# Queries and keys of the stick-breaking heads stored as two rounded parts by the first product

### What is the reference?

```python
h = _rmsnorm(x, g_in[l])
proj = h @ w_in[l]
q_sb, k_sb, v_sb, u_c, b_c, c_c, q_mem, gate = jnp.split(proj, SPLIT_POINTS, axis=-1)
y_sb = _stick_breaking_attention(
    q_sb.reshape(b, t, SB_HEADS, HEAD_DIM),
    k_sb.reshape(b, t, SB_HEADS, HEAD_DIM),
    v_sb.reshape(b, t, SB_HEADS, HEAD_DIM)).reshape(b, t, SB_WIDTH)
# A[t,s] = sigmoid(z_ts) * prod_{s<j<t} (1 - sigmoid(z_tj)), s < t
...
m = _rmsnorm(mem, g_mem[l])
mk, mv = jnp.split(m @ w_mem_kv[l], 2, axis=-1)
```

### What does the change do?

The first product now stores queries and keys as two parts in two DRAM tensors: ScalarE rounds a finished tile, VectorE subtracts, and both parts are stored; queries and keys are no longer stored unsplit. The stick-breaking stage loads parts in place of raw values and splits nothing. The parts of the first two heads, and the first two tiles of v, are loaded in the memory branch, behind the gains of its norm: 12 loads of 256 KB and two of 512 KB. In the norm helper the loads of its argument `ahead` move behind those of the gains. Semaphore and buffer declarations are left out below.

```diff
@@ -361,8 +361,6 @@
             if src_dram is not None:
                 for c in range(KC):
                     sp.dma_start(src[:, c, :], src_dram[c]).then_inc(src_loaded[c], 16)
-            for tile, rows, ahead_loaded in ahead:
-                sp.dma_start(tile, rows).then_inc(ahead_loaded, 16)
             if g_vecs:
                 for c, v in enumerate(g_vecs):
                     if v.shape[0] == P:
@@ -371,6 +369,8 @@
                         for b in range(2):
                             sp.dma_start(gain[64 * b:64 * b + 64, c:c + 1],
                                          v.rearrange("(p o) -> p o", o=1)).then_inc(gain_loaded, 16)
+            for tile, rows, ahead_loaded in ahead:
+                sp.dma_start(tile, rows).then_inc(ahead_loaded, 16)
             if store_dram is not None:
                 done = len(halves) * KC
                 sp.wait_ge(shifted if shift_cols is not None else scaled, done)
...
@@ -968,6 +973,16 @@
                 act.wait_ge(copied[s], i * NH + 2 * NH)
                 act.dma_start(out_dram[ds(col0(i, s, m, False), m), :], out_sb[s][0:m, :]).then_inc(out_free[s], 16)
 
+            def round_and_store(i, s):
+                act.wait_ge(part_free[s], i * 32 + 32)
+                for h in range(NH):
+                    act.wait_ge(copied[s], i * NH + (NH + h + 1))
+                    nc.scalar.activation(parts[0][s][:, at(h)], out_sb[s][:, at(h)], ACT.Copy).then_inc(part_hi_ready[s], 1)
+                act.wait_ge(part_hi_ready[s], i * NH + NH)
+                act.dma_start(parts_dram[0][ds(col0(i, s, P, False), P), :], parts[0][s][:, :].bitcast(F32)).then_inc(part_free[s], 16)
+                act.wait_ge(part_lo_ready[s], i * NH + NH)
+                act.dma_start(parts_dram[1][ds(col0(i, s, P, False), P), :], parts[1][s][:, :].bitcast(F32)).then_inc(part_free[s], 16)
+
             def gate_and_store(i, s):
                 for h in range(NH):
                     act.wait_ge(copied[s], i * NH + (NH + h + 1))
...
-            if gate_pair > 0:
-                with act.Fori(0, gate_pair) as i:
+            if part_pairs:
+                with act.Fori(0, part_pairs) as i:
+                    for s in range(2):
+                        round_and_store(i, s)
...
@@ -1079,6 +1102,14 @@
                 for h in range(NH):
                     dve.wait_ge(acc_ready[s], i * NH + (h + 1))
                     tt(out_sb[s][0:m, at(h)], acc[s][h][0:m, :], inv[h][0:m, :], ALU.mult).then_inc(copied[s], 1)
+
+            def part_out(i, s):
+                scale_out(i, s)
+                dve.wait_ge(part_free[s], i * 32 + 32)
+                for h in range(NH):
+                    dve.wait_ge(part_hi_ready[s], i * NH + (h + 1))
+                    tt(parts[1][s][:, at(h)], out_sb[s][:, at(h)], parts[0][s][:, at(h)].bitcast(F32),
+                       ALU.subtract).then_inc(part_lo_ready[s], 1)
...
@@ -1110,7 +1141,12 @@
             if double:
                 second_norm(1)
             dve.wait_ge(inv_ready, 2)
-            with dve.Fori(1, gate_pair + 1) as i:
+            if part_pairs:
+                with dve.Fori(1, part_pairs + 1) as i:
+                    for s in range(2):
+                        split(i, s)
+                        part_out(i - 1, s)
...
@@ -1735,7 +1771,18 @@
                         split(j, g)
 
 
-def stick_phase(nc, name, ident, neg_future, qT, kT, vT, y, spare, n_heads):
+def first_heads(tiles, q_parts, k_parts, vT):
+
+    out = []
+    for hd in range(2):
+        rows = slice(64 * hd, 64 * hd + 64)
+        for r in range(2):
+            half = slice(64 * r, 64 * r + 64)
+            out += [(tiles[2 * n + hd][half, :].bitcast(F32), part[rows, :]) for n, part in enumerate((q_parts[r], k_parts[0], k_parts[1]))]
+    return out + [(tiles[6 + c], vT[c * P:(c + 1) * P, :]) for c in range(2)]
+
+
+def stick_phase(nc, name, ident, neg_future, q_parts, k_parts, vT, y, first, first_loaded, n_heads):
 
 
 
...
 
     with Phase(nc, name) as ph:
-        q_raw, k_raw = ([spare[:, 4 * n + 2 * b:4 * n + 2 * b + 2, :].rearrange("p a t -> p (a t)") for b in range(2)] for n in range(2))
         take = [y[:, NQ // 2 + b, :] for b in range(SIG)]
-        q_two, k_hi, k_lo = ([ph.sb(f"{n}{b}", [P, T], F32R) for b in range(HEADS)] for n in ("q_two", "k_hi", "k_lo"))
-        v_raw = [ph.sb(f"v_raw{b}", [P, T]) for b in range(2)]
...
@@ -1794,47 +1841,22 @@
         @block.sync
         def _(sp):
             def load(hd):
-                b = hd % 2
-                if hd in (2, 3):
-                    sp.wait_ge(split_done, 2 * (hd - 1))
-                elif hd >= 4:
-                    sp.wait_ge(pool_split, 4 * (hd - 3))
+                b = hd % HEADS
+                if hd >= HEADS:
+                    sp.wait_ge(piece_ready, pieces_to[PER * (hd // 2 - 1)])
                 for r in range(2):
-                    sp.dma_start(k_raw[b][64 * r:64 * r + 64, :], kT[hd * 64:hd * 64 + 64, :]).then_inc(k_loaded[b], 16)
-                for r in range(2):
-                    sp.dma_start(q_raw[b][64 * r:64 * r + 64, :], qT[hd * 64:hd * 64 + 64, :]).then_inc(q_loaded[b], 16)
+                    for dst, part in ((k_hi, k_parts[0]), (k_lo, k_parts[1]), (q_two, q_parts[r])):
+                        sp.dma_start(dst[b][64 * r:64 * r + 64, :].bitcast(F32), part[hd * 64:hd * 64 + 64, :]).then_inc(loaded[b], 16)
 
             def load_v(c):
-                if c >= 2:
-                    sp.wait_ge(turned_ready, turn_of["v", c - 2, 1] + 1)
+                sp.wait_ge(turned_ready, turn_of["v", c - 2, 1] + 1)
                 sp.dma_start(v_raw[c % 2][:, :], vT[c * P:(c + 1) * P, :]).then_inc(v_loaded[c % 2], 16)
 
-            load(0)
-            load(1)
-            load_v(0)
-            load_v(1)
             for p in range(1, PAIRS):
                 load(2 * p)
                 load(2 * p + 1)
                 if p + 1 < PAIRS:
                     load_v(p + 1)
-
-        @block.gpsimd
-        def _(pool):
-            for hd in range(2, n_heads):
-                b, r, done = hd % HEADS, hd % 2, 4 * (hd - 2)
-                if hd >= HEADS:
-                    pool.wait_ge(piece_ready, pieces_to[PER * (hd // 2 - 1)])
-                pool.wait_ge(k_loaded[r], 32 * (hd // 2 + 1))
-                nc.gpsimd.tensor_copy(k_hi[b][:, :], k_raw[r][:, :]).then_inc(pool_split, 1)
-                pool.wait_ge(pool_split, done + 1)
-                nc.gpsimd.tensor_tensor(k_lo[b][:, :], k_raw[r][:, :], k_hi[b][:, :].bitcast(F32), ALU.subtract).then_inc(pool_split, 1)
-                pool.wait_ge(q_loaded[r], 32 * (hd // 2 + 1))
-                nc.gpsimd.tensor_copy(q_two[b][:, :], q_raw[r][:, :]).then_inc(pool_split, 1)
-                pool.wait_ge(pool_split, done + 3)
-                nc.gpsimd.tensor_tensor(q_two[b][64:P, :], q_raw[r][64:P, :], q_two[b][64:P, :].bitcast(F32),
-                                        ALU.subtract).then_inc(pool_split, 1)
-                pool.wait_ge(pool_split, done + 4)
 
...
@@ -1843,9 +1865,9 @@
                 b = hd % HEADS
                 if j % PER < 2:
                     if hd < 2:
-                        pe.wait_ge(split_done, 2 * hd + 2)
+                        pe.wait_ge(first_loaded, FIRST_LOADS)
                     else:
-                        pe.wait_ge(pool_split, 4 * (hd - 1))
+                        pe.wait_ge(loaded[b], LOADS * ((hd - 2) // HEADS + 1) if b >= 2 else LOADS * (hd // HEADS))
                 q = q_two[b][:, i * P:(i + 1) * P]
                 for x in range(pieces_to[j], pieces_to[j + 1]):
...
@@ -1903,12 +1928,6 @@
 
         @block.scalar
         def _(act):
-            def split(hd):
-                act.wait_ge(k_loaded[hd], 32)
-                nc.scalar.activation(k_hi[hd][:, :], k_raw[hd][:, :], ACT.Copy).then_inc(hi_ready, 1)
-                act.wait_ge(q_loaded[hd], 32)
-                nc.scalar.activation(q_two[hd][:, :], q_raw[hd][:, :], ACT.Copy).then_inc(hi_ready, 1)
-
...
 
-            split(0)
-            split(1)
             copy_turned(0)
             copy_turned(1)
             sigmoids(0)
...
@@ -1957,21 +1974,12 @@
                 dve.wait_ge(o_ready, 4 * group_of(j) + 4)
                 nc.vector.tensor_copy(y[r, hd // 2, c0:c0 + 2 * P], o_ps[group_of(j) % 2][r, j % 2, :]).then_inc(o_copied, 1)
 
-            def split(hd):
-                dve.wait_ge(hi_ready, 2 * hd + 1)
-                nc.vector.tensor_tensor(k_lo[hd][:, :], k_raw[hd][:, :], k_hi[hd][:, :].bitcast(F32), ALU.subtract).then_inc(split_done, 1)
-                dve.wait_ge(hi_ready, 2 * hd + 2)
-                nc.vector.tensor_tensor(q_two[hd][64:P, :], q_raw[hd][64:P, :], q_two[hd][64:P, :].bitcast(F32),
-                                        ALU.subtract).then_inc(split_done, 1)
-
             nc.vector.tensor_copy(eye[:, :], ident[:, :]).then_inc(consts_ready, 1)
             nc.vector.tensor_copy(mask[:, :], neg_future[:, :]).then_inc(consts_ready, 1)
```

(66 more changed lines are left out.)

### What does the profiler show before the change?

How to read it: one execution, slowest core, us unless ns; L and a number is a source line. 1 busy time by engine, 2 the same in 40 slices (tenths; PEclk the granted TensorE clock), 3 DMA queues, 4 the chain that set the end, 5 groups by cost and what they waited for, 6 DMA issues and landing times. The chain is left out here.

```text
span 4567.2 us, 51409 instructions
## 1 busy us (share of the span) xinstructions
PE 3881.7 (85%) x18727; PEld 3094.5 (68%) x18727; DVE 2753.9 (60%) x3208; ACT 1915.0 (42%) x2588; POOL 482.3 (11%) x347
## 2 busy tenths in 40 slices
PE   8995876899987897889849999999997998756479
PEld 6884744678854773767528888888885786635467
DVE  4235956431115775656469999999996334556852
ACT  2013634211114663224317777777774103454223
POOL 0001313140001212110000101100100400000020
PEclk9997988899998998989969999999997998878789
DMA  3224042122242106146239999999996233534241
GB/s 118 92 87 111 19 142 68 35 87 100 93 160 62 26 14 225 51 149 195 91 141 406 392 386 388 378 386 389 380 383 212 74 97 112 151 103 124 68 147 37
DMA packets 435455, 762.89 MB, mean 167 GB/s; under 512 B 101831, under 2 KB 264199, under 8 KB 434152
## 3 DMA queue, kind: packets, MB, share of 16 engines
q1 hardware_dynamic: 407480, 689.85, 42.9%
q10 hardware_dynamic: 23216, 54.27, 3.1%
q0 software_dynamic: 4608, 16.78, 1.4%
HBM read 643.64 MB, written 114.69 MB: 166 GB/s over the span
## 5 line engine op out<-in xcount | busy, mean ns | idle before, releaser
L71 PE MATMUL b_in_acc<-b_in_acts_hi,b_in_w_hi 128*128 128x512 f32 (+1 forms) x1456 | 573.6, 394 | 48.2 <-POOL b_in_w_lo L1132 20.9
L72 PE MATMUL b_in_acc<-b_in_acts_lo,b_in_w_hi 128*128 128x512 f32 (+1 forms) x1456 | 571.0, 392 | 0.0
L73 PE MATMUL b_in_acc<-b_in_acts_hi,b_in_w_lo 128*128 128x512 f32 (+1 forms) x1456 | 570.7, 392 | 0.0
L3965 DVE TENSOR_TENSOR experts_w_lo<-top_xT,experts_w_hi 128x2048 fp32r<-128x2048 f32 x192 | 437.3, 2290 | 62.4 <-ACT experts_w_hi L3910 62.4
L66 DVE CAST b_in_w_hi<-b_in_w 128x1024 fp32r<-128x1024 f32 (+1 forms) x91 | 65.2, 716 | 652.9 <-PE b_in_acc L73 641.6
L3965 DVE TENSOR_TENSOR experts_w_lo<-experts_ring,experts_w_hi 128x2048 fp32r<-128x2048 f32 x192 | 435.8, 2288 | 31.5 <-ACT experts_w_hi L3910 29.4
L3910 ACT ACTIVATE experts_w_hi<-top_xT 128x2048 fp32r<-128x2048 f32 x192 | 367.6, 1919 | 127.2 <-PE experts_gate L73 74.1
L3910 ACT ACTIVATE experts_w_hi<-experts_ring 128x2048 fp32r<-128x2048 f32 x192 | 367.8, 1921 | 114.7 <-PE experts_up L73 64.7
L71 PEld LDWEIGHTS b_in_acc<-b_in_acts_hi,b_in_w_hi 128*128 128x128 f32 (+1 forms) x1456 | 275.4, 189 | 111.7 <-POOL b_in_w_lo L1132 21.5
L72 PEld LDWEIGHTS b_in_acc<-b_in_acts_lo,b_in_w_hi 128*128 128x128 f32 (+1 forms) x1456 | 275.5, 189 | 58.7 <-issue 0.5
L73 PEld LDWEIGHTS b_in_acc<-b_in_acts_hi,b_in_w_lo 128*128 128x128 f32 (+1 forms) x1456 | 275.1, 189 | 58.8
(11 more groups left out here) (737 smaller groups left out, 8707.6 us busy)
## 6 DMA issues: line engine op xcount, KB each, us to landing
experts_ring<-in_w_gate SPq DMA_DIRECT2D x128, 1024.0 KB, 7.0
top_xT<-in_w_up SPq DMA_DIRECT2D x128, 1024.0 KB, 9.9
experts_ring<-in_w_down SPq DMA_DIRECT2D x64, 1024.0 KB, 9.3
top_xT<-in_w_down SPq DMA_DIRECT2D x64, 1024.0 KB, 9.2
b_in_w<-in_w_in SPq DMA_DIRECT2D x90, 512.0 KB, 3.9
proj<-b_in_out ACTq DMA_DIRECT2D x90, 512.0 KB, 2.7
b_gate<-proj SPq DMA_DIRECT2D x48, 256.0 KB, 5.0
x_spill<-top_xT SPq DMA_DIRECT2D x3, 4096.0 KB, 14.0
```

What stands on the lines that cost most here:

```text
L71: nc.tensor.matmul(out, w_hi, x_hi, start=start, stop=False)
L72: nc.tensor.matmul(out, w_hi, x_lo, start=False, stop=False)
L73: return nc.tensor.matmul(out, w_lo, x_hi, start=False, stop=stop)
L3965: nc.vector.tensor_tensor(w_lo[n % HIS][:, :, :], ring[n % RING], w_hi[n % HIS][:, :, :].bitcast(F32), ALU.subtract).then_inc(lo_ready, 1)
```

### How fast was the old version?

| what | value |
|---|---|
| median time of 3 runs | 4560.4 us (4555.65 to 4563.99) |
| the profiled execution's own time | 4569.06 us |
| its span in the profile | 4567.2 us |
| busy share of the span: TensorE, VectorE, ScalarE, GpSimd | 85%, 60%, 42%, 11% |
| memory branch: its eight gain loads are issued | from 359.56 us, in 3.65 us |
| memory branch: its first product's weights are issued | at 372.58 us |
| stick-breaking stage: first VectorE instruction | at 397.23 us |
| GpSimd's last instruction that makes a split starts | at 521.7 us |

### What did the forecast say?

The prediction took VectorE to set the stick-breaking stage's pace and to wait for TensorE in the first product. From 4560.4 us, minus 27 (splits), minus 11 (lead-in), plus 6 (early loads), it gave 4528 us, range 4515 to 4543.

### Faster or slower?

Faster: a run takes 0.74% less time than it did.

The changed kernel takes 4530.1 us, the median of 5 runs (4527.25 to 4535.89), beside 4564.0 us for the kernel before (5 runs, 4555.65 to 4569.15). The ratio is 0.9926, with a 95% interval from 0.9913 to 0.9940. The profiled execution has a span of 4527.3 us, where that of before had 4567.2 us.

What follows compares the result with a forecast made beforehand.

Steps and rivals of the forecast that it cites:

- VectorE sets the pace of this stage: Stick-breaking stage: scan and product follow each other on VectorE almost without a gap; two head pairs took 103.6 us, the third 43.6.
- GpSimd's splits stretch its instructions: Stick-breaking stage: VectorE's 128x1024 product takes 3.12 us while GpSimd splits heads, 1.23 us with GpSimd nearly idle.
- the gain at 27 us: Stick-breaking stage: three head pairs without GpSimd's splits win 147.2 - 117 = 30 us, of which 27 are kept.
- cut the gain by 3 us for TensorE's clock: Start of the stick-breaking stage: TensorE at granted clock 0.50 may hold VectorE up, so 27 of 30 us are kept.
- the 39 estimated from the third pair: Stick-breaking stage: a head pair without splits needs some 39 us, from 43.6 less 1.9 and 2.7 us.
- the 17 us from the stage's start to its first scan: Stick-breaking lead-in: loads and two heads' splits go, leaving some 6 us for turning v, first scores, a table load; 11 won.
- the early loads delay the memory branch: Memory branch: the memory product's weights queue behind 4 MB, 16 us of loading at 255 GB/s; 6 us charged.
- rounding and subtracting the 8 tiles in the first product costs nothing: First product: VectorE waited 108.2 of 155 us for TensorE and ScalarE is idle, so the added work costs nothing.
- The forecast's way to a slower kernel: Whole kernel: the 27 us are not won, early loads and tile work add delays, giving 4573 us; chance of slower 0.03.
- transfers, and not GpSimd, slow VectorE: Stick-breaking stage, slower case: VectorE's long operations come from transfers into SBUF, so the 27 us are not won.
- the early loads hold the memory product up for 16 us: Memory branch, slower case: the early loads delay the memory product for their whole 16 us.
- a microsecond of delay for each tile in the first product: First product, slower case: the chain of rounding and subtraction delays each of eight tiles by 1 us, 8 us added.

### Why was the prediction right, and which terms were mis-sized?

The main cause of the measured outcome is that GpSimd no longer reads SBUF while VectorE works. The change took its casts and subtractions out of the stick-breaking stage, and the first three pairs of heads went from 147.2 to 114.4 us. With the same casts and subtractions put back as idle work that nobody waits for, that stretch took 145.4 us and the kernel 4559.6 us; with memsets in their place, which write SBUF and read nothing, 44 us of them, the stretch took 114.4 us and the kernel 4531.5 us. The second cause is that the first heads' data are loaded one stage earlier, in the memory branch: with this alone undone the kernel took 4541.6 us and not 4530.1.

- The forecast said that VectorE sets the pace of this stage, and that GpSimd's splits stretch its instructions. Both held. It put the gain at 27 us; it is 32.8 us. It had cut the gain by 3 us for TensorE's clock, and that cut was not needed. The granted clock was 0.50 as the old stage began, from 398 to 414 us, where TensorE was busy for 3.79 us of 16; in the changed kernel it was 0.79 over the same times and 1.00 from 430 us. In the 16 us behind the first scan it was 0.83, and 0.99 with the early loads undone, and VectorE's three pairs took 114.4 us in both. Behind the first scan VectorE waited for less than 1 us in all for the sigmoids of the scores. And a pair takes 38.1 us rather than the 39 estimated from the third pair, which had lost 5.4 us to GpSimd and not 4.6.
- The forecast said that the 17 us from the stage's start to its first scan, spent on loads and on the splits of two heads, shrink to some 6. They shrank to 4.7, so 12.5 us were won and not 11. But only the loads, and not the splits, had held up the first scan: before, TensorE could not start until v had landed, at 410.21 us, and the splits of head 0 were done at 406.8; the first scan followed TensorE's start by 4.2 us before and 4.3 us after.
- The forecast said that the early loads delay the memory branch, because the weights of its product queue behind 4 MB. That held; it put the delay at 6 us, and it is 8.3 us. It was sized at 255 GB/s, a mean from 398 to 414 us before, in which two tiles of v went to 128 partitions, at 391 GB/s from 409 to 411 us. Three of the 4 MB go to 64 partitions: they moved at 215 GB/s from 364 to 378 us in the changed kernel, and at 222 to 223 GB/s with the loads put at the stage's start instead, when no engine worked. The Trainium skill, SBUF — State Buffer, section Door 1: The DMA port swizzle, says that partitions 0 to 63 and 64 to 127 reach only 8 of the 16 ports each, for about 218 GB/s; the rates measured here agree with that.
- The forecast said that rounding and subtracting the 8 tiles in the first product costs nothing. That held: TensorE stayed busy for 180.00 of 180 us, and the product ended 0.4 us earlier and not later.
- Together the terms gave 32 us and 4528 us; the two traces show 37.4 us over the same stretches, and the medians moved by 33.9 us, to 4530.1 us, from a median of the kernel before that came out 3.6 us higher than the one the forecast started from. The terms that were too small on the gain's side (5.8 and 1.5 us) were in part offset by the one too small on the cost's side (2.3 us). That the forecast came within 2.1 us is in part luck: the terms erred by 5.4 us together, and the scatter of the medians went the other way.
- The forecast's way to a slower kernel had three parts. The first was that transfers, and not GpSimd, slow VectorE: refuted, since its product of 128x1024 took 1.23 us at a DMA share of 0.86. The second was that the early loads hold the memory product up for 16 us: it was 8.3, since the loads began 9 us before the weights were issued and had moved some 1.7 of their 4.2 MB by then (189 GB/s from 363 to 372 us). The third was a microsecond of delay for each tile in the first product: there was none.

A page of the Trainium skill states the mechanism: SBUF — State Buffer, section Who interferes with whom, says that a VectorE instruction with two SBUF inputs contends with a GpSimd instruction that reads SBUF, and not with one that only writes it. The two runs with idle work on GpSimd agree with both halves: 145.4 us for the three pairs where it read, 114.4 us where it only wrote.

What stays open: whether the memory product's weights issued ahead of the early loads would save the 8.3 us was not tried.

### What carries over to other kernels?

Before work is given to an idle GpSimd, look at what VectorE does meanwhile: if VectorE sets the pace with instructions that have two inputs in SBUF, GpSimd instructions that read SBUF are paid for on the critical path, whether or not anyone waits for their results (24 of them cost 31 us here). It shows in a profile as the same instruction of the same shape with two durations (1.23 and 3.12 us), while the busy share looks healthy. Splits of an operand that a previous product makes can be had for nothing in that product, if VectorE and ScalarE wait for TensorE there, as they did here. And an early load pays only after it is charged for what queues behind it: here the memory branch grew by 8.3 us, and the next stage reached its first scan 18.9 us sooner after its start than with the same loads issued there.

### What did the runs show of the hardware?

- VectorE and GpSimd took turns, as far as the starts and ends in the traces show by whole instructions, where VectorE had two inputs in SBUF and GpSimd read SBUF. A scan of 128x128, alone 0.42 us, took up to 2.59 us in the kernel before, and one of 128x1024, alone 2.29 us, up to 4.46 us. GpSimd is held up as well: its cast of 128x1024 took from 1.04 to 3.03 us when it read as idle work.
- VectorE's copies out of PSUM were not affected: two copies of 64x256 took 0.88 us together in the kernel before and after, and 0.87 us while a cast of GpSimd's idle work ran.
- GpSimd's memsets of 128x1024 took 0.95 us each (947 to 960 ns for 48 of them) beside a busy VectorE, and VectorE's scans and products kept 0.42, 2.29 and 1.23 us, so neither engine was held up.
- Loads of 256 KB to 64 partitions, queued one behind the other, moved 222 to 223 GB/s at a DMA share of 1.00 to 1.04, with the early loads put at the stage's start. The two loads of 512 KB to 128 partitions behind them moved 382 GB/s at a share of 1.05 (413 to 416 us).
